# Compression MLP with its weights held stationary and its small slabs reordered

## The edit

In slabs 5 to 8 the operands change sides: the weights become stationary in two halves of 128 columns and the 30 input columns move, so a slab is 48 matmuls instead of 24 and its result is already transposed. The copy to rows and the transposes go. Slabs 9 and 10 change places: slab 9 is now the MLP's second matrix (`kc`), slab 10 the gates, and TensorE runs slab 7, slab 8, slab 9, head sum 3, slab 10, then the scores. In VectorE's program `hidden(1)` stays behind the low part of slab 11.

```diff
 TE_ORDER_2 = (
...
-     ("slab", 5), ("slab", 6), ("hs", 1), ("hs", 2), ("slab", 7), ("cht", 0), ("slab", 8), ("slab", 9), ("cht", 1),
-     ("slab", 10), ("hs", 3)]
+     ("slab", 5), ("slab", 6), ("hs", 1), ("hs", 2), ("slab", 7), ("slab", 8), ("slab", 9), ("hs", 3), ("slab", 10)]
...
-        return [(f"ch{(s - 5) // 2}", "ch_rows", (s - 5) // 2 + 1)]
+        return [(f"ch{(s - 5) // 2}", "ch_evac", (s - 5) // 2 + 1)]
...
     if s == 9:
+        return [("kc", "kc_evac", 3)]
+    if s == 10:
         return [("gates", "gate_exp", 1)]
-    if s == 10:
-        return [("kc", "kc_evac", 3)]
...
-            def hidden_rows(kind):
-
-                dve.wait_ge(sig["slab_used"], v2("slab_used", 7 + 2 * kind))
-                dve.tensor_copy(ch_rows[:, kind], bank(f"ch{kind}", DEPTH)[0:30, 0:256]).then_inc(once["ch_rows"], 1)
-
             def hidden(kind):
...
-                dve.wait_ge(once["ch_turned"], kind + 1)
+                dve.wait_ge(sig["slab_used"], v2("slab_used", 7 + 2 * kind))
                 dve.tensor_tensor(x.rearrange("p (a n) -> p a n", a=2),
-                                  bank(f"cht{kind}", DEPTH)[:, 0:60].rearrange("p (a n) -> p a n", a=2),
+                                  bank(f"ch{kind}", DEPTH)[:, 0:60].rearrange("p (a n) -> p a n", a=2),
...
             split_lo(dve, DEPTH, 8)
-            hidden_rows(0)
             for n in range(2):
                 head_norms(1 + n, [(q_t[:, 2 * n:2 * n + 2, :], q_t[:, 2 * n:2 * n + 2, :], N_Q, 0, 512)], 512)
             split_lo(dve, DEPTH, 9)
             hidden(0)
-            hidden_rows(1)
             split_lo(dve, DEPTH, 10)
             split_lo(dve, DEPTH, 11)
             hidden(1)
             split_lo(dve, DEPTH, 12)
-            dve.wait_ge(sig["slab_used"], v2("slab_used", 11))
+            dve.wait_ge(sig["slab_used"], v2("slab_used", 10))
...
-            def turn_hidden(kind):
-                b = open_bank(pe, DEPTH, f"cht{kind}")
-                pe.wait_ge(once["ch_rows"], kind + 1)
-                for m in range(2):
-                    ins = pe.transpose(b[:, 30 * m:30 * m + 30], ch_rows[:, kind, P * m:P * m + P], ident[0:30, 0:30])
-                ins.then_inc(once["ch_turned"], 1)
...
-                    for k in range(8):
-                        at = 480 * kind + 30 * (8 * half + k)
-                        ins = products3(pe, b[0:30, 0:256], cin_hi[:, at:at + 30], cin_lo[:, at:at + 30],
-                                        wh[:, k], wl[:, k], half + k == 0, half == 1 and k == 7)
+                    for m in range(2):
+                        c = slice(P * m, P * m + P)
+                        o = b[:, 30 * m:30 * m + 30]
+                        for k in range(8):
+                            at = 480 * kind + 30 * (8 * half + k)
+                            hi, lo = cin_hi[:, at:at + 30], cin_lo[:, at:at + 30]
+                            pe.matmul(o, wh[:, k, c], hi, start=half + m + k == 0, stop=False, skip_group_check=True)
+                            pe.matmul(o, wh[:, k, c], lo, start=False, stop=False, skip_group_check=True)
+                            ins = pe.matmul(o, wl[:, k, c], hi, start=False, stop=half == 1 and k == 7,
+                                            skip_group_check=True)
```

More of the change, by code:

```diff
@@ L206, in bank_uses_2 @@
         else:
-            signal = {"stat": "root", "sgw": "sgw_evac", "hs": "hs_root", "vturn": "vblk", "cht": "ch_evac",
+            signal = {"stat": "root", "sgw": "sgw_evac", "hs": "hs_root", "vturn": "vblk",
                       "cscores": "c_biased", "sgu": "sgu_evac", "cturn": "cturn_evac", "ot": "o_lo", "out": "out_evac"}[kind]
@@ L221 @@
 ONCE = [
-    "hs_mm", "ch_turned", "sgw_turned", "mem_turned", "vturned", "c_scores", "c_turned", "c_pv", "sgu_mm", "out_turned",
+    "hs_mm", "sgw_turned", "mem_turned", "vturned", "c_scores", "c_turned", "c_pv", "sgu_mm", "out_turned",
     "mem_scaled", "b_sum",
@@ L228 @@
     "g_square", "g_tanh", "ln_var", "ln_root", "c_exp", "mv_evac", "ab_var", "ab_root", "out_evac",
-    "step", "y_evac", "cin", "cin_lo", "sgw_masked", "mem_inv", "hs_rstd", "hs_done", "ch_rows", "ch_evac", "ch_poly", "ch_g",
+    "step", "y_evac", "cin", "cin_lo", "sgw_masked", "mem_inv", "hs_rstd", "hs_done", "ch_evac", "ch_poly", "ch_g",
     "ch_lo", "kc_evac", "neg_rstd", "g_poly", "g_out", "ln_center", "ln_done", "vblk", "c_biased", "c_ready",
@@ L445, in slab_source_2 @@
             if s == 9:
+                return A["cmp_w2_2"][0].rearrange("a (k p) n -> p (a k) n", p=P)
+            if s == 10:
                 return cols("w_in", 2304, 2328)
-            if s == 10:
-                return A["cmp_w2_2"][0].rearrange("a (k p) n -> p (a k) n", p=P)
             if s < 15:
@@ L469, in split_views_2 @@
                 return [(d[:, :, m], r[:, :, m]) for m in range(2)]
-            if s == 10:
+            if s == 9:
                 d = dst[:, 0:512].rearrange("p (k a n) -> p k a n", k=4, a=2)
@@ L473, in split_views_2 @@
                 return [(d[:, :, a], r) for a in range(2)]
-            n = 8 * 24 if s == 9 else SLAB
+            n = 8 * 24 if s == 10 else SLAB
             return [(dst[:, 0:n], src[:, 0:n])]
@@ L646, in build @@
         ch_hi, ch_lo = flat(o_hi)[:, 960:1080], flat(o_lo)[:, 960:1080]
-        ch_rows = sumsq[0:30, :].rearrange("p (a n) -> p a n", a=2)
         ch_x, ch_y, ch_z = rope[:, 0:120], rope_q[:, 0:120], rope_k[:, 0:120]
@@ L1085, in _ @@
             causal_exps(DEPTH, 1)
-            act.wait_ge(sig["slab_used"], v2("slab_used", 10))
+            act.wait_ge(sig["slab_used"], v2("slab_used", 11))
             act.wait_ge(once["neg_rstd"], 1)
@@ L2230, in slab_2 @@
                     wh, wl = w_view(DEPTH, s, 256)
-                    for k in range(8):
-                        at = 480 * kind + 30 * (8 * half + k)
-                        ins = products3(pe, b[0:30, 0:256], cin_hi[:, at:at + 30], cin_lo[:, at:at + 30],
-                                        wh[:, k], wl[:, k], half + k == 0, half == 1 and k == 7)
+                    for m in range(2):
[8 more added lines that the diff above has]
+                                            skip_group_check=True)
                     ins.then_inc(sig["slab_used"], 1)
-                elif s == 10:
+                elif s == 9:
                     b = open_bank(pe, DEPTH, names[0])
@@ L2247, in slab_2 @@
                     ins.then_inc(sig["slab_used"], 1)
-                elif s == 9:
+                elif s == 10:
                     b = open_bank(pe, DEPTH, names[0])
@@ L2292, in pair_2 @@
                 slab_pair(pe, DEPTH, s, names, {0: 0, 23: 16, 27: 24}[s])
-            steps_2 = {"slab": slab_2, "pair": pair_2, "stat": stat_2, "hs": head_sums, "sgw": turn_token_weights, "cht": turn_hidden, "mem": turn_memory,
+            steps_2 = {"slab": slab_2, "pair": pair_2, "stat": stat_2, "hs": head_sums, "sgw": turn_token_weights, "mem": turn_memory,
                        "vturn": turn_compressed_values, "cscores": compressed_scores, "cturn": turn_compressed,
```

## The computation

```python
def compress_blocks(k, pos, w1, b1, w2, b2):
    ...
    blocks = jnp.concatenate([kc[:, :-1], kc[:, 1:]], axis=2) + pos[None, None, :, None, :]
    flat = blocks.transpose(0, 1, 3, 2, 4).reshape(B, -1, H, CMP_BLOCK * d)   # 30 rows x 2048
    h = jax.nn.gelu(flat @ w1 + b1)                                           # 30 x 256
    return h @ w2 + b2                                                        # 30 x 64

def nsa_attention(q, kv, gate_logits, ...):
    kc = rms_norm_2(compress_blocks(k_cmp, ...), k_norm_g[0])
    vc = compress_blocks(v_cmp, ...)
    ...
    g = jax.nn.sigmoid(gate_logits.astype(jnp.float32)).reshape(B, T, H, G, N_BRANCH).astype(q.dtype)
    o = g[..., 0:1] * o_cmp + g[..., 1:2] * o_slc + g[..., 2:3] * o_win
```

## The kernel as it stood

| | |
|---|---|
| time, median of 3 runs (lowest to highest) | 1468.57 us (1466.48 to 1477.56) |
| the profiled execution: its time, its span | 1468.57 us, 1466.8 us |
| TensorE matmul busy | 1312.4 us (89%) |
| TensorE weight load busy (overlaps matmul) | 1269.2 us (87%) |
| VectorE busy | 826.3 us (56%) |
| ScalarE busy | 665.5 us (45%) |
| mean granted TensorE clock | 0.936 |

### Profiler output for the unedited kernel

The page is one execution under the profiler, slowest core; times in us unless marked ns, Lnnn a source line. Parts: engine busy times, 40 slices in busy tenths (PEclk is TensorE's granted clock), DMA queues, the critical chain, the costliest instruction groups (busy, mean ns, idle before and its releaser), DMA issues.

```text
span 1466.8 us, 24342 instructions
## 1 busy us (share of the span) xinstructions
PE 1312.4 (89%) x10125; PEld 1269.2 (87%) x10125; DVE 826.3 (56%) x874; ACT 665.5 (45%) x937; POOL 85.2 (6%) x65
## 2 busy tenths in 40 slices
PE   3999898889999899898887999998788987799999
PEld 3988897779999898788777999997688886799998
DVE  5476436555654465743554665446847765666542
ACT  5365434345544345444444454433445544445432
POOL 3000002020000000000201000001100000000000
PEclk8999899999999999899898999999968888899999
DMA  6723333333656532424333365565343023246553
GB/s 187 229 90 118 124 123 100 112 115 120 214 184 201 175 106 89 144 75 148 124 116 115 95 196 196 189 189 143 112 139 115 30 89 113 87 144 202 197 182 109
DMA packets 195585, 203.02 MB, mean 138 GB/s; under 512 B 5717, under 2 KB 191848, under 8 KB 195472
## 3 DMA queue, kind: packets, MB, share of 16 engines
q1 hardware_dynamic: 192704, 194.82, 41.7%
q0 software_dynamic: 2464, 5.99, 1.3%
q10 hardware_dynamic: 303, 0.61, 0.1%
HBM read 200.33 MB, written 3.16 MB: 139 GB/s over the span
## 4 chain that ended last, share of the span: by engine, by line
PE 75%; DVE 10%; ACT 7%; issue 6%; DMA 2%; POOL 0%; DVEq 0%; ACTq 0%; SPq 0%; POOLq 0%
PE bank L555 14%; PE bank L556 14%; PE bank L557 14%; PE bank L2044 6%; PE bank L2042 6%; PE bank L2040 6%; ACT w_hi L509 3%; DVE w_lo L519 3%; PE bank L596 3%; PE bank L597 2%; PE bank L598 2%; DVE head_sq L1510 1%; PE bank L1902 1%; PE bank L1963 1%; PE bank L1957 1%
## 5 line engine op out<-in xcount | busy, mean ns | idle before, releaser
L519 DVE TENSOR_TENSOR w_lo<-raw,w_hi 128x2048 fp32r<-128x2048 f32 (+7 forms) x210 | 424.0, 2029 | 452.0 <-ACT w_hi L509 451.9
L509 ACT ACTIVATE w_hi<-raw 128x2048 fp32r<-128x2048 f32 (+7 forms) x210 | 354.8, 1704 | 471.6 <-PE bank L557 193.7
L555 PE MATMUL bank<-act_hi,w_hi 128*128 128x256 f32 x1096 | 313.4, 286 | 0.2 <-DVE act_lo L1727 0.2
L556 PE MATMUL bank<-act_lo,w_hi 128*128 128x256 f32 x1096 | 310.9, 284 | 0.0
L557 PE MATMUL bank<-act_hi,w_lo 128*128 128x256 f32 x1096 | 310.9, 284 | 0.0
L555 PEld LDWEIGHTS bank<-act_hi,w_hi 128*128 128x128 f32 x1096 | 211.3, 193 | 1.1 <-DVE act_lo L1727 0.9
L2040 PE MATMUL bank<-h_hi,w_hi 128*128 128x256 f32 x768 | 212.2, 276 | 0.0
L2042 PE MATMUL bank<-h_lo,w_hi 128*128 128x256 f32 x768 | 212.0, 276 | 0.0
L2044 PE MATMUL bank<-h_hi,w_lo 128*128 128x256 f32 x768 | 212.0, 276 | 0.0
L556 PEld LDWEIGHTS bank<-act_lo,w_hi 128*128 128x128 f32 x1096 | 211.3, 193 | 0.2
L557 PEld LDWEIGHTS bank<-act_hi,w_lo 128*128 128x128 f32 x1096 | 211.2, 193 | 0.0
(11 more groups left out here) (326 smaller groups left out, 2177.1 us busy)
## 6 DMA issues: line engine op xcount, KB each, us to landing
raw<-in_w_up_dram SPq DMA_DIRECT2D x32, 1024.0 KB, 5.4
raw<-in_w_down_dram SPq DMA_DIRECT2D x32, 1024.0 KB, 5.2
raw<-in_w_ff_dram SPq DMA_DIRECT2D x32, 1024.0 KB, 5.4
raw<-in_w_in_dram SPq DMA_DIRECT2D x23, 1024.0 KB, 5.4
raw<-in_w_xk_dram SPq DMA_DIRECT2D x8, 1024.0 KB, 5.2
raw<-in_w_xv_dram SPq DMA_DIRECT2D x8, 1024.0 KB, 5.2
raw<-in_w_mix_out_dram SPq DMA_DIRECT2D x8, 1024.0 KB, 5.2
raw<-in_w_xq_dram SPq DMA_DIRECT2D x8, 1024.0 KB, 5.2
```

The source lines that it names most:

```text
L509: ins = act.activation(d, r, ACT.Copy)
L519: ins = dve.tensor_tensor(d, r, h.bitcast(F32), ALU.subtract)
L555: pe.matmul(o, stat_hi, mov_hi, start=first, stop=False)
L556: pe.matmul(o, stat_hi, mov_lo, start=False, stop=False)
```

## A guess before measuring

A chain through weight splits, norms and the compression MLP was taken to set the order; +2 (split), +8 to +10 (gates), -1 (GELU), -3 (slab 11) gave about +7, later waits absorbing perhaps 1: 1474.5 us, range 1467 to 1480.

## Measured

Slower: a run takes 1.5% more time than it did.

The change makes the kernel slower: 1493.11 us median (1487.62 to 1497.28, 4 runs) against 1467.53 us (1465.37 to 1477.56, 4 runs). Over all 15 runs of the changed kernel (median 1491.40 us) the ratio is 1.0147, 95% interval 1.0117 to 1.0177; on 1467.5 us that is about 22 us, between 17 and 26.

What follows compares the result with a forecast made beforehand.

Steps and rivals of the forecast that it cites:

- at full clock an estimated 0.11 us each, about 10.6 us more busy time: Slabs 5 to 8 on TensorE: going from 96 to 192 matmuls at full clock adds about 10.6 us busy time.
- the idle stretch ahead of them: TensorE before the scores, which started at 1079.11 us: the clock is lower there after TensorE's idle stretch.
- Narrow columns save nothing per instruction: Compression slabs: matmuls with 128x128 weights and few columns cost as much each, so four slabs go from 96 to 192.
- The doubled matmuls fall into TensorE's idle time: Slabs 5 to 8: most of the about 10.6 us extra falls into TensorE's idle time during VectorE's head norms.
- The gates reach the path: The gates slab, 48 matmuls, now stands between head sum 3 and the scores: +8 to +10 us.
- the split of slab 12: Slab 12's weight split now waits for the kc slab: 2 us later than before.
- The MLP's second half: The second GELU stays behind the split of slab 11's weights, so it gains about 1 us.
- the 3 us that should come back at slab 11: Slab 11 no longer waits for the gate exponential (1.30 us idle) and runs wholly at full clock: -3 us.
- The way to a faster time, a clock kept high by denser matmuls: Compression stage: gates then cost 5 us, scores shrink by 2 to 3, the rest is repaid: about 1466 us.

## Looking back

### Why the prediction was wrong

The change took the kernel from 1467.5 to 1493.1 us; 1474.5 us were forecast, with a range of 1467 to 1480. Two causes of about equal size make the loss. The first, which the forecast did not have, is TensorE's granted clock: the change runs the compression MLP's first matmuls with 30 moving columns, and while they follow one another without a gap the clock falls to half. With the clock held high there, the changed kernel took 1482.5 us. The second is the order: the gate matmuls now hold up the scores, at half clock. With slabs 9 and 10 exchanged and nothing else changed, the kernel took 1484.3 us. The forecast had this cause, but too small. With both taken away it took 1467.4 us.

- **"... at full clock an estimated 0.11 us each, about 10.6 us more busy time": this is the step that failed.** The spacing was 0.11 us only for the first 5.6 us. Then the clock went to 0.50 with TensorE busy in 9.90 of 9.90 us, and the spacing to 0.21. Read from the starts, the four slabs took about 33 us instead of about 11, over 20 us more and not 10.6. So the extra work did not stay in TensorE's idle time: slab 8, the last of the four, ended so late that it, not the DMA, released the split of slab 11 (ScalarE's rounding of the next full-size weight slab, into the place of slab 8 in the ring of three), 9.1 us later than before. With the same 192 matmuls moving their columns eight times over, the clock stayed at 1.00 and slab 11 went back to its DMA; the time fell to 1482.5 us. The kernel before had a sign of this: its 24-column gate matmuls ran at 0.50 to their end, over 10 us. The forecast put that down to the idle stretch ahead of them alone.
- **Narrow columns save nothing per instruction: right.** At the high clock 30-column matmuls start 0.111 us apart, and those with 240 or 256 columns 0.12 us apart. The Trainium skill, page "TensorE: Matmul & The Clock Gate", section "Back-to-back issue gap", says that in a stream of weight loads and matmuls both set the spacing. The trace agrees that the columns alone do not: behind the same weight loads, 30 and 240 columns differ by 0.01 us.
- **The doubled matmuls fall into TensorE's idle time: right, as long as the clock holds.** With the columns moved eight times over and the gates again ahead of the MLP's second matrix (kc), 192 matmuls in place of 96 gave 1467.4 us against 1469.9 for the kernel before.
- **The gates reach the path: right, with the sum too low.** With the exchange alone, the split of slab 12 was 2.1 us late (2 forecast), and the gates put 10.2 us more between head sum 3 (the last norm's sum, behind kc) and the scores (8 to 10 forecast). The MLP's second half ran 1.2 us early (1 forecast), but this is no term of its own: head sum 3 was still 2.1 us late. Of the 3 us that should come back at slab 11, only the 1.3 us of idle time did: after the gates the clock was still 0.50, in the scores and in slab 11's first 3.8 us. So slab 11's matmuls started 11.0 us late where 7 were forecast, and the kernel took 1.009 times as long. By the medians this alone puts the time above the range: the two kernels without the first cause took 1482.5 and 1484.3 us.
- **The way to a faster time, a clock kept high by denser matmuls:** the change did the opposite. It came nearest with wide columns and the gates straight behind slab 8, where the gates ran at 0.88 and the kernel took 1467.4 us; the scores still ran at 0.50. Wide columns in the gates too were not tried.

### What to carry to other kernels

Before turning a matmul so that its short side is the moving one, look at the granted clock of stretches that already have such narrow matmuls, and cost them at the clock shown there, not at full clock. A filler that runs in another chain's waiting time costs its whole length once it is put on the chain: here about 10 us of gate matmuls. And TensorE's idle time took the extra work for nothing only as long as nothing waited for the ring place that the work held: here slab 11 did, for 9.1 us.

### What the runs showed of the hardware that was not expected

TensorE lost the high clock while busy: 5.60 us of gapless 30-column matmuls at 1.00, then 9.90 us of the same at 0.50. It came back at about 1065.4 us, behind 512-column head sums that ran from 1061.58 us, and was gone again by 1069 us. The 24-column gate matmuls lost it too: placed straight behind the wide matmuls they ran at 1.00 for 4.6 us and at 0.50 from 1070.2 us on, again without a gap. The Trainium skill, page "TensorE: Matmul & The Clock Gate", Part 1, says that the gate follows how busy TensorE has lately been. By the busy time of the profile, which was full throughout, neither the falls nor the rise would follow, and here the measurement decides: a full busy time in the profile did not keep the clock. Moving eight times the columns through the same weight loads kept 1.00 and made the kernel faster by 8.5 to 10.6 us. What the gate counts was not tried.

The start of the stage, behind unchanged instructions, differs by up to 10.9 us between profiles (1022.62 to 1033.51 us). Two spans should not be subtracted without looking where they part.
